# Expert output products of the last 96 blocks in three bf16 passes, and the gate matrix grouped by eight blocks

## What was changed

The output products of blocks 32 to 127 (`n >= late`) go from float32 to three bf16 products: high times high, high times low and low times high. ScalarE casts the block of `v` (128x1024) and `gh` (128x384) to bf16; VectorE subtracts each from its original to get the low parts. Both use three buffers in rotation, in memory that the hidden products used before. TensorE waits for the low parts. A slot of the `v` loads comes free when the low part of `v` is made, and not when the product is done. The schedule weighs an early block 2.3 late ones instead of 2.0 when it spreads the gather pairs. In DRAM the gate matrix has the group of eight blocks outside the group of 32 tokens, so that a read takes 3 KB in a row for each partition instead of 1 KB pieces, and a write puts 1 KB pieces instead of 16 KB in a row.

```diff
-        ends = [2.0 * min(n + 1, late) + max(0, n + 1 - late) for n in range(NK)]
+        ends = [2.3 * min(n + 1, late) + max(0, n + 1 - late) for n in range(NK)]
...
-                sp.dma_start(gst[g % 2][:, b], gates[:, b, J * g:J * g + J, :]).then_inc(g_in[g % 2], 16)
+                sp.dma_start(gst[g % 2][:, b], gates[:, g, b]).then_inc(g_in[g % 2], 16)
...
-                    act.dma_start(gates[:, b], gs[b % 2][:]).then_inc(sv[b % 2], 16)
+                    act.dma_start(gates[:, :, b], gs[b % 2][:].rearrange("p (g j) t -> p g j t", j=J)).then_inc(sv[b % 2], 16)
...
             def output(n):
+                if n >= late:
+                    s = (n - late) % 3
+                    v_hi, v_lo = (h[s].rearrange("p k e -> p (k e)") for h in (eh.u_hi, eh.u_lo))
+                    terms = ((gh_hi, v_hi), (gh_hi, v_lo), (gh_lo, v_hi))
+                    pe.wait_ge(vl, n - late + 1)
+                    pe.wait_ge(rest, n - late + 1)
+                    for t in range(ND):
+                        for i, (g, v) in enumerate(terms):
+                            for x in range(2):
+                                last = nc.tensor.matmul(psF[:, t, x, :], g[:, s, P * t:P * t + P], v[:, BANK * x:BANK * x + BANK],
+                                                        start=False, stop=(n == NK - 1 and i == 2))
+                    last.then_inc(added, 1)
+                    return
...
                 if vlast[n] is not None:
-                    act.wait_ge(added, vlast[n] + 1)
+                    if vlast[n] < late:
+                        act.wait_ge(added, vlast[n] + 1)
+                    else:
+                        act.wait_ge(vl, vlast[n] - late + 1)
...
+            def v_high(n):
+                if n < late or n >= NK:
+                    return
+                act.wait_ge(v_in[vslot[n]], 16 * vturn[n] + 16)
+                act.wait_ge(eh.hp, NK)
+                if n >= late + 3:
+                    act.wait_ge(added, n - 2)
+                nc.scalar.activation(eh.u_hi[(n - late) % 3].rearrange("p k e -> p (k e)"), vbuf[vslot[n]],
+                                     ACT.Copy).then_inc(vh, 1)
+
+            def gated_high(n):
+                if n < late:
+                    return
+                act.wait_ge(gated, n + 1)
+                if n >= late + 3:
+                    act.wait_ge(added, n - 2)
+                nc.scalar.activation(gh_hi[:, (n - late) % 3, :], gh[n % 3][:], ACT.Copy).then_inc(cast, 1)
...
                 for m in range(vnext[n], vnext[n + 1]):
                     v(m)
+                v_high(n + 1)
+                gated_high(n)
                 gather.gelu(act, begun + paired(n))
...
-                if n >= 3:
+                if 3 <= n < late + 3:
                     dve.wait_ge(added, n - 2)
                 nc.vector.tensor_tensor(gh[n % 3][:].rearrange("p (b t) -> p b t", t=TB),
...
                 eh.take_low(dve, n + 1 + eh.DEPTH)
+                if late <= n + 1 < NK:
+                    dve.wait_ge(vh, n + 2 - late)
+                    s = (n + 1 - late) % 3
+                    nc.vector.tensor_tensor(eh.u_lo[s].rearrange("p k e -> p (k e)"), vbuf[vslot[n + 1]],
+                                            eh.u_hi[s].rearrange("p k e -> p (k e)"), ALU.subtract).then_inc(vl, 1)
                 while gather.paired < begun + paired(n):
                     gather.pair(dve)
+                if n >= late:
+                    dve.wait_ge(cast, n - late + 1)
+                    s = (n - late) % 3
+                    nc.vector.tensor_tensor(gh_lo[:, s, :], gh[n % 3][:], gh_hi[:, s, :], ALU.subtract).then_inc(rest, 1)
...
-        gates = nc.dram_tensor("gates", [P, TD // 32, NK, 32], F32, kind="Internal").ap()
+        gates = nc.dram_tensor("gates", [P, NK // J, TD // 32, J, 32], F32, kind="Internal").ap()
```

More of the change, by code:

```diff
@@ L30 @@
 W = PH * TK
+J = 8
 F32 = mybir.dt.float32
@@ L1287, in _, with peer_experts @@
                 sp.wait_ge(sv[s], 16 * (NBL // 2))
-def peer_experts(nc, cst, modT, uv, gates, hid, gather, eh, late, tag):
-    J, TB = 8, 32
+def peer_experts(nc, cst, modT, uv, gates, hid, gather, eh, h_hi, h_lo, late, tag):
+    TB = 32
     NB = TD // TB
@@ L1312, in peer_experts @@
         last_sum = sem("ex_last_sum")
-        ends = [2.0 * min(n + 1, late) + max(0, n + 1 - late) for n in range(NK)]
+        vh, vl, gh_hi, gh_lo = sem("ex_vh"), sem("ex_vl"), h_hi[:], h_lo[:]
+        cast, rest = sem("ex_cast"), sem("ex_rest")
+        ends = [2.3 * min(n + 1, late) + max(0, n + 1 - late) for n in range(NK)]
         begun = gather.paired
@@ L1369, in output @@
                                                 vbuf[vslot[n]][:, BANK * x:BANK * x + BANK],
-                                                start=(n == 0), stop=(n == NK - 1))
+                                                start=(n == 0), stop=False)
                 last.then_inc(added, 1)
@@ L1482, in peer @@
         peer_gates(nc, cst, pk, gates, gather, eh, tiles, tag)
-        peer_experts(nc, cst, modT, uv, gates, hid, gather, eh, late, tag)
+        peer_experts(nc, cst, modT, uv, gates, hid, gather, eh, h_hi, h_lo, late, tag)
 NQ, NKV = AH * HD // P, AKV * HD // P
```

## What the kernel has to compute

```python
def _peer(x, w_q, sub_keys, u, v):           # 640 tokens, 16384 experts, 1024 features
    ...                                       # eidx: 8 heads x 16 chosen experts a token, gate: softmax weights
    def block(args):
        xb, ib, gb = args
        hb = jax.nn.gelu(jnp.einsum('tkd,td->tk', u[ib], xb), approximate=False)
        return jnp.einsum('tk,tkd->td', gb * hb, v[ib])
```

## Baseline

| | before |
|---|---|
| time, median of 3 (lowest to highest) | 4380.03 us (4379.7 to 4383.71) |
| profiled execution | 4378.52 us, span 4377.0 us |
| PE busy | 4093.4 us (94%) |
| PEld busy | 2310.6 us (53%) |
| DVE busy | 2834.8 us (65%) |
| ACT busy | 868.7 us (20%) |
| POOL busy | 638.1 us (15%) |
| HBM read, written | 1004.36 MB, 92.01 MB, 250 GB/s over the span |
| mean granted TensorE clock | 0.973 of full speed |
| DMA share and rate, 4000 to 4100 us | 1.02, 395 GB/s |

### Its profile

One profiled execution on the slowest core, in us unless ns is written; L12 is line 12 of the kernel. 1 busy time (PEld: TensorE's weight loads), 2 busy tenths in 40 slices (PEclk: granted clock), 3 DMA queues, 4 the chain that ended last, 5 costly groups with the idle time before them and its releaser, 6 DMA issues. The chain is left out here.

```text
span 4377.0 us, 50040 instructions
## 1 busy us (share of the span) xinstructions
PE 4093.4 (94%) x17278; PEld 2310.6 (53%) x17278; DVE 2834.8 (65%) x6191; ACT 868.7 (20%) x1479; POOL 638.1 (15%) x548
## 2 busy tenths in 40 slices
PE   7999989899999899999998777998999989999998
PEld 4767655555555555444444555565555545544443
DVE  1676644766679687666645675367778967766663
ACT  3121112122234311000002253211114421100000
POOL 0000000012211132222210000001221222222220
PEclk9999999999999999999999999999999999999999
DMA  4111141199989999999961000116998999999994
GB/s 157 48 47 48 59 155 68 42 346 378 374 304 373 357 384 361 388 398 386 391 260 52 24 1 30 66 49 259 354 340 331 377 349 382 379 394 400 386 391 155
DMA packets 290624, 1099.15 MB, mean 251 GB/s; under 512 B 30576, under 2 KB 130032, under 8 KB 221424
## 3 DMA queue, kind: packets, MB, share of 16 engines
q0 software_dynamic: 74752, 539.00, 31.2%
q1 hardware_dynamic: 140784, 309.99, 20.1%
q10 hardware_dynamic: 74880, 247.50, 14.6%
HBM read 1004.36 MB, written 92.01 MB: 250 GB/s over the span
## 5 line engine op out<-in xcount | busy, mean ns | idle before, releaser
L827 POOL DMA_INDIRECT room_p<-in_uv,ga_eidx_p x512 | 620.4, 1212 | 3068.6 <-DVEq L854 1921.5
L1368 PE MATMUL ex_psF_p<-ex_vst_p,ex_gh_p 128*128 128x512 f32 x1920 | 841.9, 594 | 11.2 <-DVE ex_gh_p L1446 5.5
L933 PE MATMUL sl_psH_p<-eh_spare_p,eh_ust_p 128*128 128x384 f32 x1920 | 638.6, 492 | 23.5 <-PEq L667 23.2
L853 DVE SCALAR_TENSOR_TENSOR ga_acc_p<-room_p,ga_ge_p,ga_acc_p 128x1024 f32<-128x1024 f32 x504 | 625.2, 1282 | 21.5 <-issue 1.3
L839 DVE CUSTOM_DVE_ANT_0 room_p<-room_p,hx_p 128x1024 f32<-128x1024 f32 x512 | 605.9, 1220 | 33.5 <-DMA room_p<-in_uv,ga_eidx_p 18.8
L1368 PEld LDWEIGHTS ex_psF_p<-ex_vst_p,ex_gh_p 128*128 128x128 f32 x1920 | 363.7, 191 | 448.7 <-issue 436.1
L933 PEld LDWEIGHTS sl_psH_p<-eh_spare_p,eh_ust_p 128*128 128x128 f32 x1920 | 364.0, 192 | 275.1 <-issue 37.6
L933 PE MATMUL gt_psH_p<-eh_spare_p,eh_ust_p 128*128 128x384 f32 x1152 | 494.5, 520 | 12.5 <-ACT eh_ge_p L942 9.0
L1368 PE MATMUL ex_psF_p<-eh_ust_p,ex_gh_p 128*128 128x512 f32 x1152 | 499.6, 592 | 0.0
L1368 PEld LDWEIGHTS ex_psF_p<-eh_ust_p,ex_gh_p 128*128 128x128 f32 x1152 | 219.2, 190 | 275.2 <-issue 275.2
L712 PE MATMUL ps_psA_p<-room_p,ps_wst_p 128*128 128x128 f32 (+1 forms) x1024 | 287.1, 440 | 16.3 <-ACTq L150 16.3
(11 more groups left out here) (241 smaller groups left out, 4389.7 us busy)
## 6 DMA issues: line engine op xcount, KB each, us to landing
eh_ust_p<-in_uT SPq DMA_DIRECT2D x256, 512.0 KB, 8.4
ex_vst_p<-in_uv ACTq DMA_DIRECT2D x160, 512.0 KB, 8.1
gates<-gt_gs_p ACTq DMA_DIRECT2D x24, 2048.0 KB, 12.1
ex_gst_p<-gates SPq DMA_DIRECT2D x128, 384.0 KB, 14.9
eh_ust_p<-in_uv ACTq DMA_DIRECT2D x96, 512.0 KB, 8.5
hidden<-eh_ge_p ACTq DMA_DIRECT2D x192, 192.0 KB
ex_est_p<-hidden SPq DMA_DIRECT2D x192, 192.0 KB, 14.0
rec_wst<-in_ada_w SPq DMA_DIRECT2D x48, 512.0 KB, 5.4
```

What stands on the lines that cost most here:

```text
L827: self.nc.gpsimd.indirect_dma_start(self.slot[s % self.RING], None, self.uv, bass.IndirectOffsetOnAxis(self.eidx[:, s:s + 1], 0)).then_inc ...
L853: nc.vector.scalar_tensor_tensor(acc[:], row, self.gw[:, s:s + 1], acc[:], op0=ALU.mult, op1=ALU.add)
L933: last = self.nc.tensor.matmul(self.psH[m % 2][:, 0:TD], self.ust[m % self.RAW][:, k, :], self.h_all[:, k, :], start=(k == 0), stop=(k == ...
L1368: last = nc.tensor.matmul(psF[:, t, x, :], gh[n % 3][:, P * t:P * t + P], vbuf[vslot[n]][:, BANK * x:BANK * x + BANK], start=(n == 0), sto ...
```

## Expected

VectorE's work plus its wait for the cast was to bound the late blocks: 2 x 2.6 + 5.4 + 2 = 12.6 us per two blocks, 583 us a layer against 495, +176 us for two; shaded to 4545 us, range 4420 to 4620.

## On the chip

Change in run time: +8.5%.

The changed kernel takes 4751.14 us (median of 4 runs, 4748.38 to 4753.17) against 4379.86 us of the kernel before in the same series (4375.48 to 4383.71): 371 us more, a ratio of 1.0848 with a 95% interval of 1.0829 to 1.0866. The profiled execution has a span of 4751.6 us.

What follows compares the result with a forecast made beforehand.

Steps and rivals of the forecast that it cites:

- VectorE's wait for the cast of `v`: Late blocks: ScalarE's cast waits for output(n-2) to leave the third buffer, so VectorE stands about 2 us per two blocks.
- TensorE's products get 1.25 us a block cheaper: Late blocks: 5.15 us of products become 3.90 us; 240 us would go over 192 blocks if TensorE stayed the bound.
- VectorE alone needs 5.25 us a block: Late blocks: 2.6 us with the low parts and gaps plus 2.65 us of gather pairs, no gain.
- the late blocks of a layer take 583 us: Late blocks: 90 x 6.2 + 6 x 4.1 = 583 us a layer against 495, from a 12.6 us two-block cycle.
- the gate matrix's order saves transfer time off the path: Gate matrix in DRAM: its new order saves transfer time, but not on the late blocks' path; no size given.
- early blocks keep TensorE's pace: Early blocks of the expert stage: TensorE still sets their pace; no change in time was put on them.
- Shading the forecast toward a smaller wait: Late blocks: the wait was taken a little smaller than the sum gave, for a forecast of 4545 us.
- The full sum: Late blocks, before shading: +88 us a layer, +176 us for two layers.

## Review

### Why the prediction was right in its direction and wrong in its size

The direction and the main mechanism were right, the size was less than half: +165 us forecast (4545 us), +371 us measured (4751.14), above the range that ended at 4620. The step that failed is the length of VectorE's wait for the cast of `v`: about 2 us in two blocks were forecast, with TensorE's output at the full clock, and 4.29 us were measured, because the output begins at the low clock. The main cause of the outcome is a closed ring of waits in the 96 late blocks, where 305 of the 372 us are lost: ScalarE's cast of the next block of `v` needs a buffer that TensorE's output still reads, that output starts only after VectorE has done the block's gather pair and the low part of `gh` behind it, and VectorE then stands for the cast. Cut at either place the ring is gone: with the low part of `gh` moved ahead of the pair the kernel took 4413.4 us, with a fourth buffer for the halves of `v` 4413.15 us, 338 us less than the changed kernel.

1. That TensorE's products get 1.25 us a block cheaper, 240 us in all: right on TensorE (3.9 us of products a block at the full clock), and worth nothing, as forecast: with the ring cut and the gate matrix in its old order the kernel took 4378.07 us against 4380.42, ratio 0.9996 (0.9985 to 1.0007). Its late blocks are 33 us shorter than before and its early blocks 33 us longer.

2. That VectorE alone needs 5.25 us a block, which is no gain: right in its conclusion, and a little too much: with the ring cut a cycle of two blocks takes VectorE 10.22 us, of which 0.64 us is a wait, so its own work is 9.58 us, 4.8 us a block. It is not the only limit there. When the subtraction that makes the low part of `v` was left out as well, the kernel took 4398.08 us, no faster, because VectorE then waits for loads of stored hidden values (57 us of 300). The transfers ran near 365 GB/s, and single issues of these loads held SyncE for up to 16.8 us; which of the two makes the loads late stays open.

3. That the cast comes late, VectorE stands about 2 us in a cycle of two blocks of 12.6 us, and the late blocks of a layer take 583 us: the mechanism was right, and the wait is the term that was mis-sized: it is 4.29 us, the cycle 13.87 us, the late blocks of a layer take 654 and 657 us. What was missing is TensorE's clock. I took the output to run at the full clock, 4.2 us; no term of the sum stood for a lower one. But TensorE idles 4.5 us in each cycle, and its granted clock in these stretches is 0.86 against 1.00 in the kernel before: the first products after the idle time are 0.42 us apart and later ones 0.22, the lower and the upper of its two levels, 1.2 and 2.4 GHz. The cast starts 5.74 us after the low part of `gh` is made. With twenty extra products, which nobody reads, in the idle time the clock is 1.00, the cast starts after 4.31 us, the wait is 2.86 us, the cycle 12.44 us and the late blocks of a layer take 580 us; the kernel took 4604.48 us, 147 us less. The Trainium skill, page "TensorE: Matmul & The Clock Gate", section "What's actually happening", says that the array's clock stands at 1.2 GHz by default and after idle time, and that activity brings it to 2.4 GHz; the trace agrees, with 0.42 and 0.22 us between products. In this kernel the low clock is paid by ScalarE's cast, which waits for the whole output, and by VectorE, which waits for the cast.

   That the late blocks at the full clock come so near the forecast, 580 us for 583, is in part luck: two errors cancel. The wait is 2.86 us there and not 2, and the rest of the cycle, VectorE's own work, 9.58 us and not 10.6.

4. That the gate matrix's order saves transfer time off the path: wrong in sign. Alone, in the kernel before, it cost 36 us (4414.64 us, ratio 1.0076, 1.0059 to 1.0093), all of it in the gate stage, because a split write holds ScalarE's queue. The next DMA issue behind it takes 0.34 to 7.56 us, against 0.33 us, and TensorE's waits for ScalarE's activation of the hidden products rise in the first layer from 4.4 to 13.2 us and those for VectorE from 7.2 to 12.3. These waits are 14 of that layer's 18 us; the other 4 were not followed.

5. That early blocks keep TensorE's pace: right up to the last hidden product (277.5 and 276.7 us from the first to the last, against 277.5 and 278.3 before), wrong for the step from there to the first late block, which is 17 us longer in each layer. The first cast of `v` waits there for TensorE's last float32 output, and in the first layer VectorE stands 9.84 us for the cast and TensorE then idles 10.44 us. This is not the ring of the late blocks: with the ring cut and the old gate order the step is as long, 31.0 and 31.5 us. When the low part of `v` is left out as well it takes 20.1 us, so some 11 us are the price of starting with that part; the other 6 were not separated from the heavier share of pairs (2.3 for 2.0).

6. Shading the forecast toward a smaller wait made it worse; no line of the trace spoke for it. The full sum stood at +176 us, all of it in the late blocks. By stage lengths of the two layers, the late blocks are 154 us longer with TensorE kept at the full clock (579.7 + 580.3 against 504.5 + 501.4) and another 151 us longer without (654.1 + 657.1); 35 us lie in the gate stage and 32 in the early blocks, together 372 us. So the sum misses 151 us by the clock and 67 us by the two stages that it put at nothing, and it has 22 us too much for the late blocks at the full clock, 16 of them because it put these blocks before at 495 us a layer, where they took 503.

### What to carry to other kernels

When a change takes work from TensorE and gives preparation to two other engines, draw the ring of waits with its buffers, and put the operation that TensorE waits for ahead of everything in its engine's queue that TensorE doesn't need. Where the change makes TensorE idle between bursts, work the sum out at the lower clock too (here 4.5 us idle in 13.87 us went with a clock of 0.86), and ask which other limits lie just below the one that is lifted. Before you regroup a DRAM tensor, look at which engine issues the side that gets the small pieces, and at what stands behind that issue in its queue.

### What the runs showed of the hardware

- A DMA issue can hold its engine long. A 2048 KB write in 1 KB pieces for each partition takes 0.52 to 0.64 us to issue itself, against 0.33 us in 16 KB pieces; but the next issue on that engine, of a 192 KB store, took 0.34 to 7.56 us, against 0.33 us. With the low part of `gh` ahead of the pair and the old order put back it took 0.33 to 0.48 us again. The reads show the same on SyncE: in the kernel before, a 192 KB load took up to 10.37 us to issue where the gate matrix is read in 1 KB pieces, and 2.89 us with the new order alone, in 3 KB pieces. The Trainium skill, page "DMA: Bandwidth & Descriptors", section "Anatomy of one DMA — SWDGE (gpsimd) path", calls descriptor generation small and says that one can emit a lot before it costs. That section is about DMAs that GpSimd issues, and no run here tests it; for ScalarE and SyncE the runs show a cost, on the issue that comes after.
- Work that nobody reads can make a kernel faster: twenty products, 3.41 us, in TensorE's idle time of each cycle took 147 us from the changed kernel, with the granted clock of the late blocks at 1.00 in place of 0.86.
- The transfers reach 413 GB/s over 100 us in the early blocks of the changed kernel (a share of 1.01), and 411 GB/s with the ring cut and the old order (1.02). The Trainium skill, page "DMA: Bandwidth & Descriptors", section "Where 436 GB/s comes from", gives 435 GB/s as the ceiling of the ports; no 100 us stretch of the two layers' gate and expert stages was above 413 GB/s.
